# Column-group statistics, reordered stage beginnings, five more weight buffers and GpSimd low halves in a two-layer hybrid backbone

### What does this kernel compute?

```python
for l in range(DEPTH):                                   # DEPTH = 2
    mod_x = silu(c) @ w_mod[l] + b_mod[l]                # shift, scale, gate; mod_c from c_ctx
    hx = rms_norm(x, norm_w[l]) * (1.0 + scale_x) + shift_x
    hc = rms_norm(ctx, norm_w[l]) * (1.0 + scale_c) + shift_c
    px, pc = project(hx, w_in[l]), project(hc, w_in[l])  # b, c, u, z_a, q, k, v, z_b, g_a, g_b
    q_x, k_x = rope_2d(q), rope_2d(k)                    # v_x, and k_c, v_c without rope
    attn_x = latent_attention(q_x, k_x, v_x, k_c, v_c, attn_sink[l])   # +-128 tokens and all context
    y_a = (b * short_conv(c * u, conv_w)) * silu(z_a) @ w_a_out
    y_b = (attn * silu(z_b)) @ w_b_out
    out_x = (sigmoid(g_a) * y_a + sigmoid(g_b) * y_b) @ w_o
    if not last:
        ctx = ctx + gate_c * out_c                       # out_c likewise, for the context
    x = x + gate_x * out_x
return rms_norm(x, final_norm_w)
```

### Which lines change?

- The statistics of layer 0's input: TensorE sums the squares in four groups of 224 tokens, each with 32 columns of ones into 32 partitions of its own, so that square root and reciprocal work on 224 columns; four matmuls ("spread") bring the result back to all partitions and ScalarE copies it.
- Before layer 0's attention the transposed values and the stacks of queries and keys stand ahead of three filling slots; before, the fillings stood between them (six slots, now five).
- Five raw buffers ("mid") lie where keys and values of the attention lie, and are used between the two attentions.
- In the rest of layer 0's fillings a modulation row is put after each slot, not after each tile.
- The beginning of layer 1 has another order: normalizations in smaller pieces, all queries ahead of values and keys, two fillings more. Layer 1 has its own small buffers for normalization and convolution.
- GpSimd writes the low halves of the eight context output tiles (wc) and of layer 1's values and keys.

The diff, cut:

```diff
 XK = KT // XCHUNKS
 GROUPS, ROWS = 4, 32
+CHUNK = KEYS // GROUPS
+MID = 5
...
                 it += [("square", j) for j in range(KT)]
-                it += [("stat", 0, 0), ("stat", 0, 1), ("rstd", 0, 0)]
+                it += [("stat", 0, 0), ("rstd", 0, 0), ("spread",)]
...
                 fill(1)
                 modulate()
-                fill(2)
-                it += [("stack", keys, 0), ("stack", keys, 1)]
+                it.append(("vturn", 0))
                 fill(1)
-                it += [("stack", keys, 2), ("vturn", 0)]
-                fill(1)
-                it += stacks
-                fill(1)
+                it += stacks + [("stack", keys, n) for n in range(3)]
+                fill(3)
                 blocks, n_fill = [1, 2, 3, CTX_BLK, CTX_BLK + 1], (2, 1)
...
                 it += [("modv", 1, 0, 3 * KT), wc[3], ("own",)]
+                qs.append(queries(3))
                 for n in range(KT // 2):
-                    it += [wc[KT // 2 + n], ("norm", 1, 0, 2 * n, 2 * n + 2)]
-                qs.append(queries(3))
-                it += qs[0][0] + qs[1][0] + qs[2][0] + [v[0], ("stat", 1, 1), ("rstd", 1, 1), ("norm", 1, 1, 0, KT)]
-                it += [("table",), k[0]] + qs[3][0]
+                    it += [wc[KT // 2 + n], ("norm", 1, 0, n, n + 1)]
+                it += qs[0][0] + qs[1][0] + [("stat", 1, 1), ("table",), ("norm", 1, 0, 4, 6)]
+                it += qs[2][0] + [("norm", 1, 0, 6, 8), ("rstd", 1, 1)] + qs[3][0] + [("norm", 1, 1, 0, KT)]
+                fill(2)
+                it += [v[0], k[0]]
                 fill(1)
                 it += [v[1], k[1]]
                 keys = k[0][1]
                 it += [("vturn", 1), ("stack", keys, 0), ("stack", keys, 1)]
-                fill(1)
+                fill(2)
                 it += qs[0][1]
                 fill(4)
                 blocks, n_fill = [2], (4, 3)
...
                 fill(1)
-                if not begun:
-                    modulate()
+                modulate()
...
+        attended = max(n for n, item in enumerate(self.items) if item[0] == "av" and item[1].layer == 0)
+        keyed = next(n for n, item in enumerate(self.items)
+                     if item[0] == "vturn" and item[1] or item[0] == "stack" and (item[1].kind, item[1].layer) == ("k", 1))
+        users = [[] for _ in range(RAW + MORE + EARLY + MID)]
+        free = [-1] * RAW + [last_split[n // 2].ends for n in range(MORE)] + [-1] * EARLY + [attended] * MID
...
+                if slot >= RAW + MORE + EARLY:
+                    return t.begins > attended and t.ends < keyed
                 return slot < RAW or t.raw in early
...
-            t.slot = min(filter(allowed, range(RAW + MORE + EARLY)), key=lambda slot: free[slot])
+            t.slot = min(filter(allowed, range(RAW + MORE + EARLY + MID)), key=lambda slot: free[slot])
...
+        z6 = zone([("mid", [P, MID, KT * P], F32)],
+                  [("kS", [P, 2, KV_HEADS, KEYS], F32R), ("v_all", [P, KEYS // BLK, KV_HEADS, P], F32R)])
+        mid, kS, v_all = z6["mid"], z6["kS"], z6["v_all"]
...
+                  [("yf", [P, CT, BLK], F32), ("h_own", [P, KT, BLK + 2], F32), ("x_own", [P, KT, BLK], F32),
+                   ("hf1", [P, 4, LAT], F32), ("cb1", [P, BLK + 2], F32), ("cu1", [P, BLK + 2], F32),
+                   ("cv1", [P, BLK], F32), ("th1", [P, BLK], F32)],
...
+        def grouped():
+
+            return sq[:, 1, CHUNK:2 * CHUNK]
...
+        def low_on_pool(t):
+            return t.kind == "wc" or t.layer == 1
...
-                if before and before.split and t.slot < RAW:
-                    wait_split(sp, before)
+                if RAW <= t.slot < RAW + MORE and before:
+                    wait_used(sp, before)
                 elif before:
-                    wait_used(sp, before)
+                    wait_raw_free(sp, before)
+                elif t.slot >= RAW + MORE + EARLY:
+                    wait_summed(sp, x_av[0])
                 sp.dma_start(raw_tile(t), wt[t.raw]).then_inc(raw_got[t.slot], 16)
...
+            for at in range(len(plan.items)):
+                for t in plan.split_after.get(at, []):
+                    if low_on_pool(t):
+                        pool.wait_ge(w_hi, t.u + 1)
+                        pool.tensor_tensor(halves(t, 1), raw_tile(t), halves(t, 0).bitcast(F32), ALU.subtract)\
+                            .then_inc(w_lo[t.ws()], 1)
+
...
+                    for before in plan.mid_last[:4]:
+                        wait_raw_free(act, before)
...
+                    wait(act, sq_used, k - 2)
                     act.activation(to[:, 0:STORE], xs[:, k, :], ACT.Square).then_inc(sq_ready, 1)
                     act.activation(to[:, STORE:KEYS], xo[:, k, :], ACT.Square).then_inc(sq_ready, 1)
...
+                    a, w = stat_parts(1)[n] if layer else (0, CHUNK)
                     act.wait_ge(const_ready, 7)
                     act.wait_ge(sum_done, stat_before(layer) + n + 1)
-                    act.activation(acc[:, a:a + w], pS[:, n * BANK:n * BANK + w], ACT.Sqrt,
+                    act.activation(acc[:, a:a + w] if layer else grouped(), pS[:, n * BANK:n * BANK + w], ACT.Sqrt,
                                    bias=eps[:, 0:1], scale=1.0 / D).then_inc(rms_ready, 1)
+                elif kind == "spread":
+
+                    for h in range(2):
+                        act.wait_ge(spread_done, h + 1)
+                        act.activation(acc[:, 2 * h * CHUNK:2 * (h + 1) * CHUNK].rearrange("p (g t) -> p g t", g=2),
+                                       pp[:, 2 * h:2 * h + 2, 0:CHUNK], ACT.Copy, scale=1.0 / ROWS)\
+                            .then_inc(acc_ready, 1)
...
+                        for before in plan.mid_last[3:]:
+                            wait_raw_free(act, before)
...
                 for t in plan.low_after.get(n, []):
-                    low(t)
+                    if not low_on_pool(t):
+                        low(t)
...
+                    for part in range(2):
+                        dve.wait_ge(acc_ready, part + 1)
+                        if k:
+                            dve.wait_ge(hl_ready, norm_before(0, part, k - 1) + 1)
+                        scaled(0, part, k, hf[:, part])
+                        if k == part == 0:
+                            low(plan.split[0])
+                    lowered(0, 0, k, hf[:, 0])
                     if k:
-                        for part in range(2):
-                            dve.wait_ge(hl_ready, norm_before(0, part, k - 1) + 1)
-                            scaled(0, part, k, hf[:, part])
-                        lowered(0, 0, k, hf[:, 0])
...
-                    for n, (a, w) in enumerate(stat_parts(0)):
-                        pe.wait_ge(sq_ready, sq_before(-1, k, n) + 1)
-                        pe.matmul(pS[:, n * BANK:n * BANK + w], ones[:], squares(k)[:, a:a + w],
-                                  start=(k == 0), stop=(k == KT - 1))\
-                            .then_inc(sum_done if k == KT - 1 else sq_used, 1)
+                    for g in range(GROUPS):
+                        pe.wait_ge(sq_ready, sq_before(-1, k, int((g + 1) * CHUNK > STORE)) + 1)
+                        last = pe.matmul(pS[g * ROWS:(g + 1) * ROWS, 0:CHUNK], ones[:, 0:ROWS],
+                                         squares(k)[:, g * CHUNK:(g + 1) * CHUNK], start=(k == 0), stop=(k == KT - 1))
+                    last.then_inc(sum_done if k == KT - 1 else sq_used, 1)
+                elif kind == "spread":
+
+                    pe.wait_ge(rstd_ready, 1)
+                    for g in range(GROUPS):
+                        rows = slice(g * ROWS, (g + 1) * ROWS)
+                        last = pe.matmul(pp[:, g, 0:CHUNK], ones[rows, :], grouped()[rows, :], start=True, stop=True)
+                        if g % 2:
+                            last.then_inc(spread_done, 1)
                 elif kind == "first":
 
                     kind, k = item[1:]
                     t = plan.find(kind, 0, 0)
                     if k == 0:
-                        pe.wait_ge(rms_ready, STATS[0])
+                        pe.wait_ge(acc_ready, 2)
                         wait_split(pe, t)
                     for n, part in enumerate(t.parts):
                         pe.wait_ge(hl_ready, norm_before(0, n, k) + 1)
```

More of the change, by code:

```diff
@@ L413, in number @@
         last_split = [[t for t in self.split if t.ws() == w][-1] for w in range(WS)]
-        users = [[] for _ in range(RAW + MORE + EARLY)]
-        free = [-1] * RAW + [last_split[n // 2].ends for n in range(MORE)] + [-1] * EARLY
+        attended = max(n for n, item in enumerate(self.items) if item[0] == "av" and item[1].layer == 0)
[3 more added lines that the diff above has]
+        free = [-1] * RAW + [last_split[n // 2].ends for n in range(MORE)] + [-1] * EARLY + [attended] * MID
         for t in self.tiles:
@@ L429, in number @@
             before.append(t)
```

(80 more changed lines are left out.)

3 lines of the change are left out of this document (removed).

### What does the profiler show before the change?

The page is one execution under the profiler, slowest core; times in us unless marked ns, Lnnn a source line. Parts: engine busy times, 40 slices in busy tenths (PEclk is TensorE's granted clock), DMA queues, the critical chain, the costliest instruction groups (busy, mean ns, idle before and its releaser), DMA issues.

```text
span 746.9 us, 15391 instructions; the slowest of 8 cores (742.1 to 746.9 us)
## 1 busy us (share of the span) xinstructions
PE 684.1 (92%) x5370; PEld 649.5 (87%) x5370; DVE 396.8 (53%) x887; ACT 273.2 (37%) x589; POOL 1.5 (0%) x11
## 2 busy tenths in 40 slices
PE   4578994999999999999999999999879889999995
PEld 2367894999999999999999999999869889899995
DVE  0536745755756767656554423332534886665323
ACT  4323643343344343434333331124323546223212
POOL 0000000000000000000000000000000000000000
PEclk9769996999999999999999999999989999999998
DMA  8648340323132232042324383433344547775770
GB/s 226 227 123 259 101 113 29 85 75 97 46 96 57 86 103 68 31 130 65 89 59 130 95 256 119 165 113 114 101 157 147 161 159 258 244 221 194 233 248 29
DMA packets 27771, 99.11 MB, mean 133 GB/s; under 512 B 2992, under 2 KB 4656, under 8 KB 27568
## 3 DMA queue, kind: packets, MB, share of 16 engines
q1 hardware_dynamic: 27552, 95.50, 41.1%
q10 hardware_dynamic: 144, 2.63, 1.2%
HBM read 97.59 MB, written 0.52 MB: 131 GB/s over the span
## 4 chain that ended last, share of the span: by engine, by line
PE 65%; DVE 16%; issue 8%; ACT 5%; DMA 4%; DVEq 1%; ACTq 0%; SPq 0%
PE pp L1437 14%; PE pp L1439 13%; PE pp L1438 13%; PE pp L1447 8%; DMA raw<-wt 3%; PE pS L1565 3%; PE pM L1475 2%; PE pS L1494 2%; DVE hf L1069 2%; DVE ws L1057 2%; PE pS L1551 2%; PE pS L1552 1%; PE pp L1576 1%; DVE acc L1063 1%; PE pp L1577 1%
## 5 line engine op out<-in xcount | busy, mean ns | idle before, releaser
L1437 PE MATMUL pp<-hS,ws 128*128 128x256 f32 (+2 forms) x768 | 243.0, 316 | 5.0 <-DVE ws L1057 2.7
L1439 PE MATMUL pp<-hS,ws 128*128 128x256 f32 (+2 forms) x768 | 238.8, 311 | 0.0
L1438 PE MATMUL pp<-hS,ws 128*128 128x256 f32 (+2 forms) x768 | 238.6, 311 | 0.0
L1437 PEld LDWEIGHTS pp<-hS,ws 128*128 128x128 f32 x768 | 145.6, 190 | 11.4 <-issue 11.3
L1438 PEld LDWEIGHTS pp<-hS,ws 128*128 128x128 f32 x768 | 146.3, 190 | 0.0
L1439 PEld LDWEIGHTS pp<-hS,ws 128*128 128x128 f32 x768 | 146.1, 190 | 0.0
L1057 DVE TENSOR_TENSOR ws<-raw,ws 128x1024 fp32r<-128x1024 f32 x67 | 81.6, 1219 | 25.5 <-ACT ws L775 25.4
L775 ACT ACTIVATE ws<-raw 128x1024 fp32r<-128x1024 f32 x67 | 70.5, 1053 | 32.3 <-PE pp L1439 32.2
L926 ACT ACTIVATE tg<-pp 128x384 f32<-128x384 f32 (+2 forms) x48 | 18.3, 384 | 96.3 <-PE pp L1439 71.5
L1447 PE MATMUL pp<-h_own,more 128*128 128x128 f32 (+1 forms) x352 | 41.3, 274 | 0.0
L1354 DVE TENSOR_TENSOR pt<-pS,pt 128x512 fp32r<-128x512 f32 (+1 forms) x56 | 31.4, 607 | 17.9 <-ACT pt L981 17.9
(11 more groups left out here) (185 smaller groups left out, 1010.2 us busy)
## 6 DMA issues: line engine op xcount, KB each, us to landing
raw<-wt SPq DMA_DIRECT2D x134, 512.0 KB, 4.9
more<-wt SPq DMA_DIRECT2D x32, 512.0 KB, 5.4
early<-wt SPq DMA_DIRECT2D x6, 512.0 KB, 6.3
xs<-xs_in SPq DMA_DIRECT2D x4, 642.0 KB, 9.8
x<-xs_in ACTq DMA_DIRECT2D x1, 2568.0 KB, 13.2
xo<-xo_in SPq DMA_DIRECT2D x4, 254.0 KB, 11.0
out<-h_own SPq DMA_DIRECT2D x2, 256.0 KB, 2.6
mask_f<-mask_in SPq DMA_DIRECT2D x1, 384.0 KB, 6.3
```

What stands on the lines that cost most here:

```text
L1437: pe.matmul(o, hi, a[:, 0, k, c], start=first, stop=False)
L1438: pe.matmul(o, hi, a[:, 1, k, c], start=False, stop=False)
L1439: last = pe.matmul(o, lo, a[:, 0, k, c], start=False, stop=end)
```

### How fast was the old version?

| | |
|---|---|
| time, median of 3 | 763.67 us (749.61 to 766.63) |
| the profiled execution | 748.47 us; span of its slowest core 746.9 us |
| spans of the 8 cores | 742.1 to 746.9 us |
| busy: TensorE, VectorE, ScalarE, GpSimd | 684.1, 396.8, 273.2, 1.5 us |
| mean granted TensorE clock | 0.970 of full speed |
| weight tile splits: low half on VectorE (L1057) | 67 of 1.22 us |
| largest wait of TensorE for VectorE | 10.2 us, for the stacked queries (L1045) before the first scores (L1551) |
| waits of TensorE for weights, 500 to 650 us | 5.2 us (modulation rows, L1475), 1.8 us (L1447) |

### What was predicted before the run?

TensorE was taken to bound the kernel for most of its span; 5, 11 and 9 us sum to 25 from the profiled 748.5, allowing for new waits 727 us, 8 in 10 between 714 and 742.

### Faster or slower?

The edit saved 1.1% of the run time.

The changed kernel takes 741.91 us (median of 4, 741.11 to 742.19). Against the kernel before the ratio is 0.989 (95% interval 0.9866 to 0.9914), about 8 us faster. Some executions of these kernels, the median of before among them, run with the clock of one die lowered and take some per cent longer; ratios compare the others. The profiled executions went from 748.47 to 742.05 us.

A forecast was written before the change was run, and what follows sets the result against it.

The forecast's parts named there:

- three places: Where TensorE starves: the opening, the start of layer 0's attention, the turn from layer 0 to layer 1; 25 us in sum.
- the second stretch: Layer 1's beginning, between 520 and 640 us: the later of two stretches, TensorE idling 7.0 us, was to get shorter.
- if it needs twice VectorE's time it keeps pace: Context output tiles: one passes every 2.86 us, its low half costs VectorE 1.22 us; GpSimd at twice that keeps up.
- The output projections: Before layer 1, between 520 and 640 us: five more raw buffers should end the waits for weights; no separate size.
- the 9 us: Layer 1's beginning: gain from five more raw buffers, finer normalization and low halves taken from VectorE, counted as 9 us.
- The attention's start: Layer 0's attention: stacks ahead of three fillings put about 10 us of matmuls behind the chain, removing most idle time; 11 us.
- The opening: Layer 0's input statistics: column groups end some 4 us earlier, two later reciprocals fall out, spreading adds about 1.5; 5 us.
- The strongest way to no gain: Layer 1: GpSimd needs 5 us per low half, eight tiles cost 17 us more, ending at about 750 us; no separate chance.

### Why was the prediction wrong?

The prediction said: 25 us in three places, 5 in the opening, 11 before layer 0's attention, 9 around the beginning of layer 1, hence 727 us. Measured were 742 us, about 8 us gained and the slow end of the stated range (714 to 742).

**The main cause: the new beginning of layer 1, with GpSimd's low halves, gives back what the output projections gain and more.** With its old order and all low halves on VectorE, the rest of the change ran in 734.1 us, and TensorE ended 8.8 us earlier (725.0 against 733.8 us). The spans of the cores in all executions agree: a median of 738.3 us with the whole change, 731.1 with both undone, 737.3 with only GpSimd's part undone, 735.0 with only the order undone. The loss lies between the last wc tile and layer 1's first scores. TensorE's waits there sum to 8.8 us against 4.3 with both undone (medians of the cores), and the granted clock is 0.88 to 0.94 in place of 1.00 on every core.

The step of the prediction that failed is "finer normalization, and low halves taken from VectorE, should shorten the second stretch". Three things were missing from it.

First, the normalization is a chain: VectorE scales a piece, ScalarE rounds it, VectorE takes the rest. Beside a wc tile in the new order VectorE handles one piece and then stands 1.26 us for ScalarE, which is rounding weights meanwhile. One piece with a low half costs 4.27 us per tile, two pieces 4.81: halving the pieces hardly shortens a tile and leaves four pieces for later. With the low halves on VectorE in both, layer 1's latent tokens were normalized 30.8 us after the start of the fifth wc tile in the new order and 25.4 in the old. TensorE meets this in the changed kernel as a gap of 4.8 us before the statistics. Moving the statistics two query tiles later moved the gap and gained nothing (743.7 to 746.7 us). That VectorE sets the pace beside these tiles could be read from the kernel before. The prediction took 2.86 us for the passing of a wc tile, from two results between which VectorE had no normalization to do; the last three tiles, with it, each waited for their low halves. TensorE's waits there, from 555 to 645 us:

```profile
PE pp L1437 <- DVE ws L1057: 2.7, 3, 1.3
```

Second, GpSimd's help was priced by its own pace alone: "if it needs twice VectorE's time it keeps pace". The pace was right: 2.4 us against 1.22. But while it subtracts, VectorE's operations with both inputs in SBUF stand still: the second normalization step took 1.87 to 2.33 us in place of 0.62, an addition 1.56 and 2.21 in place of 0.42. The Trainium skill states this in "SBUF — State Buffer", section "Who interferes with whom": a VectorE instruction with two SBUF inputs contends with a GpSimd instruction that reads SBUF, and the second to issue waits; this trace agrees. What it costs depends on what else limits: in the old order taking GpSimd out brought 4.1 us (729.1 to 725.0 us), in the new order nothing clear (733.8 and 733.4 us). There the gap before the statistics shrank to 3.4 us, but TensorE met a wait of 2.3 us before a filling instead.

Third, the new order puts one filling more behind layer 1's stacks of keys. TensorE stands there 3.9 us until VectorE, which writes the stacks and a convolution first, frees a bank. This wait is 3.9 us in each of the three kernels with the new order, whether the context was normalized 40.4 or 42.8 us after the start of the fifth wc tile, so it does not come from the late normalization; in the old order it is 1.9 to 2.1 us. No run took this filling out alone, so what each of the three costs in time is not shown.

**The output projections** were part of the 9 us, and this step came out: TensorE gained 4.1 us between the last attention output and the last wc tile (8.8 to 12.9), and no wait for weights is left. Whether the five buffers or the new places of the modulation rows did it is not shown, since no run had one without the other.

**The attention's start** was right in its mechanism and mis-sized: 11 us were expected, 7.9 came (1.1 gained before it, 9.0 after). A gap of 5.1 us is left, for the last stack of keys, in place of 10.2. As the only change the reordered stacks gained 8.2 us there but 4.5 us at the end: in the output projections, where TensorE waited for weights as long as before, the granted clock was at its lower level for 13.7 us in place of 3.4.

**The opening** was mis-sized: 5 us expected, 1.1 by the traces, 2 to 3 by undoing it. Three terms were missed. The limit behind TensorE's sums is the arrival of the tokens (on the slowest core ScalarE waits 3.63, 0.74 and 1.14 us for the last three chunks), so the squares end only 0.7 us earlier and the roots behind the sums begin 1.7 us earlier (medians of the cores), where 4 us were expected for the squares. The spreading stands in front of the first modulation row, which before ran on TensorE beside the roots and reciprocals: the first product comes 2.6 us later than before. And between 50 and 64 us the clock is at half for 6.8 us or more on every core, where before this was so on two of eight; from the third to the fourth channel block TensorE then takes 7.8 to 9.0 us, where six cores of the kernel before take 5.7.

The strongest way to no gain that was named, GpSimd too slow at 5 us a half, did not happen; GpSimd cost time in another way.

### What carries over to other kernels?

Price work moved to another engine by what it does to the engine it is taken from: here each GpSimd subtraction held VectorE's operations with two SBUF inputs until it was done, so that 0.62 us became up to 2.33. Cut a step that goes to and fro between two engines into finer pieces only where the engine has other work to do during the round trip; otherwise each piece pays the wait again. And a stage that is reached earlier does not keep the gain by itself: with the stacks alone, 5.7 of 7.9 us were lost again in the output projections. Change one stage at a time, and read the same marks and the granted clock after each.

### What did the runs show of the hardware?

VectorE's operation on data from PSUM and SBUF (L1340) took 0.48 us beside a GpSimd subtraction as without one, and a reciprocal with one SBUF input kept its 2.54 us; only operations with two SBUF inputs were held up. GpSimd is held up too: its subtraction that began while VectorE ran a row of such operations (L1255) took 3.02 us in place of 2.4.

A wait costs more than its length where the clock falls behind it. Stretches of the changed kernel around its gaps of 4.8 and 3.9 us (length, busy time of TensorE, its weight loads, VectorE, ScalarE and GpSimd, granted clock, DMA share, GB/s):

```profile
585.00:590.00 5.00, 4.48 (x40) 4.29 (x38) 3.58 (x4) 2.03 (x4) 2.54 (x2) 1.00 0.05 16
590.00:594.00 4.00, 0.00 (x0) 0.00 (x0) 3.40 (x5) 0.51 (x2) 2.07 (x1) 0.84 0.09 22
594.00:600.00 6.00, 5.70 (x26) 5.55 (x27) 4.70 (x15) 3.99 (x8) 0.00 (x0) 0.54 1.00 395
...
626.00:632.00 6.00, 2.29 (x21) 2.09 (x19) 5.22 (x13) 1.75 (x5) 0.00 (x0) 0.86 0.90 316
632.00:638.00 6.00, 5.86 (x31) 5.89 (x32) 2.94 (x11) 1.06 (x4) 0.00 (x0) 0.57 0.15 33
```

TensorE stood for 4.8 us, the granted clock fell to its lower level (1.2 of 2.4 GHz) during the wait and stayed there for most of the next 6 us: the two query tiles behind it took 3.62 and 2.37 us in place of 1.95. That adds 2.1 us (1.67 + 0.42) to the gap. The same follows the gap of 3.9 us, with a clock of 0.57 from 632 to 638 us. With the old order and all low halves on VectorE the longest wait between the last wc tile and the first scores was 2.1 us, and the clock stayed at 1.00 on every core. In the opening of the kernel before, the two cores on which the clock fell at 56 to 57 us needed 7.8 and 7.9 us from the third to the fourth channel block, the others 5.7.
